# Turning the next quarter's x among the projection tiles of a hybrid decoder layer

**Profile.** One profiled execution on the slowest core, in us unless ns is written; L12 is line 12 of the kernel. 1 busy time (PEld: TensorE's weight loads), 2 busy tenths in 40 slices (PEclk: granted clock), 3 DMA queues, 4 the chain that ended last, 5 costly groups with the idle time before them and its releaser, 6 DMA issues. The chain is left out here.

```text
span 4327.5 us, 69853 instructions
## 1 busy us (share of the span) xinstructions
PE 3889.3 (90%) x26848; PEld 3184.7 (74%) x26849; DVE 2442.1 (56%) x4140; ACT 1982.9 (46%) x3138; POOL 555.3 (13%) x842
## 2 busy tenths in 40 slices
PE   7899999999988877999888876999499999999698
PEld 5687877777766646777777765999378888887587
DVE  2454554555555426777777654444576555567465
ACT  2433333343333215666656653222176555566465
POOL 0111112111121211111111112000110000001120
PEclk9999999999999988999999987999699999999799
DMA  4443443443333341000000005433388666679542
GB/s 132 135 118 96 130 110 101 121 117 88 103 95 81 81 105 37 14 13 18 18 16 18 20 15 175 135 124 103 126 330 329 233 233 233 239 296 386 191 146 92
DMA packets 512952, 557.22 MB, mean 129 GB/s; under 512 B 106285, under 2 KB 374573, under 8 KB 511629
## 3 DMA queue, kind: packets, MB, share of 16 engines
q1 hardware_dynamic: 480084, 461.10, 33.8%
q0 software_dynamic: 16416, 59.78, 3.7%
q10 hardware_dynamic: 16176, 32.55, 2.0%
HBM read 439.78 MB, written 113.57 MB: 128 GB/s over the span
## 5 line engine op out<-in xcount | busy, mean ns | idle before, releaser
L530 PE MATMUL fr_fb<-fr_hT_h,fr_w_h 128*128 128x512 f32 (+1 forms) x1312 | 531.8, 405 | 7.7 <-DVE fr_hT_r L985 6.0
L530 PE MATMUL fr_fb<-fr_hT_r,fr_w_h 128*128 128x512 f32 (+1 forms) x1312 | 529.8, 404 | 0.0
L530 PE MATMUL fr_fb<-fr_hT_h,fr_w_r 128*128 128x512 f32 (+1 forms) x1312 | 529.7, 404 | 0.0
L965 DVE TENSOR_TENSOR fr_w_r<-fr_w_raw,fr_w_h 128x1024 fp32r<-128x1024 f32 (+1 forms) x164 | 198.2, 1209 | 488.8 <-ACT fr_w_h L781 487.7
L1981 DVE TENSOR_TENSOR aq_p_lo<-aq_t_bank,aq_p_hi 128x512 fp32r<-128x512 f32 x412 | 283.1, 689 | 190.7 <-ACT aq_p_hi L1874 184.3
L1874 ACT CAST aq_p_hi<-aq_t_bank 128x512 fp32r<-128x512 f32 x412 | 238.4, 581 | 254.7 <-PE aq_t_bank L1781 247.5
L805 ACT COPY fr_zs<-fr_fb 128x512 f32<-128x512 f32 (+1 forms) x148 | 87.0, 588 | 504.8 <-PE fr_fb L530 504.4
L530 PEld LDWEIGHTS fr_fb<-fr_hT_h,fr_w_h 128*128 128x128 f32 (+1 forms) x1312 | 247.8, 189 | 71.8 <-issue 10.4
L530 PEld LDWEIGHTS fr_fb<-fr_hT_h,fr_w_r 128*128 128x128 f32 (+1 forms) x1312 | 247.7, 189 | 63.0 <-issue 11.2
L530 PEld LDWEIGHTS fr_fb<-fr_hT_r,fr_w_h 128*128 128x128 f32 (+1 forms) x1312 | 248.1, 189 | 61.5 <-issue 9.6
L134 PE MATMUL ex_gu<-wx_gate_w,ex_xT 128*128 128x512 f32 x1176 | 288.2, 401 | 4.7 <-DVE ex_xT L2737 4.7
(11 more groups left out here) (472 smaller groups left out, 8720.9 us busy)
## 6 DMA issues: line engine op xcount, KB each, us to landing
wx_raw<-in_w_exp_gate_up SPq DMA_DIRECT2D x64, 2048.0 KB, 9.3
fr_w_raw<-in_w_in SPq DMA_DIRECT2D x160, 512.0 KB, 3.9
wx_raw<-in_w_exp_down SPq DMA_DIRECT2D x32, 2048.0 KB, 9.6
s_z<-fr_zs SPq DMA_DIRECT2D x160, 256.0 KB
s_rows<-ex_y ACTq DMA_DIRECT2D x50, 512.0 KB, 4.3
mx_mg<-s_z SPq DMA_DIRECT2D x32, 512.0 KB, 7.4
fr_zc<-s_z SPq DMA_DIRECT2D x15, 903.0 KB, 6.7
sh_shared<-in_x SPq DMA_DIRECT2D x16, 512.0 KB, 5.3
```

Source lines behind the costliest of these rows:

```text
L530: ins = pe.matmul(bank[0:cols_, :], (w_h, w_h, w_r)[p][:, k, c, 0:cols_].bitcast(F32R), (hT_h, hT_r, hT_h)[p][:, c, :].bitcast(F32R), star ...
L965: dve.tensor_tensor(w_r[:, m % 2, :, 0:cols_].bitcast(F32R), w_raw[:, m % 2, :, 0:cols_], w_h[:, m % 2, :, 0:cols_], ALU.subtract).then_in ...
```

**Old kernel.**

- time, median of 3 runs: 4324.97 us (4321.24 to 4327.88)
- the profiled execution's own time: 4329.26 us
- its span: 4327.5 us
- TensorE busy: 3889.3 us, 90% of the span
- VectorE busy: 2442.1 us, 56%
- ScalarE busy: 1982.9 us, 46%
- first stage's last projection tile copied at: 1546.2 us

**Reference program.**

```python
h = _rmsnorm(x, g_mix[i])                 # x: 2048 x 1024
z = h @ w_in[i]                           # 1024 x 5144 columns
zr, zk, zv, zw, za, zg = _split(_token_shift(z[..., :RW_IN], mu_shift[i]), RW_SIZES)
...
y_rw = _rwkv7_time_mix(zr, zk, zv, zw, za, zg, ...)   # recurrence over tokens
```

**Change tried.** The turns of quarter q+1 are placed one by one behind tiles 28 to 35 of quarter q. Their transposes are copied by ScalarE back into x's own buffer `x_t`, in place of the part that was transposed. While the last tile of quarter q runs, ScalarE copies the high part of each block of features from `x_t` to `hT_h` as soon as the last tile has read that block, and VectorE subtracts it into `hT_r`. The first tile of quarter q+1 waits for each block. The first quarter is turned as before.

```diff
         self.jobs, self.tile_no, self.turn_no = [], {}, {}
+        self.jobs += [("turn", 0, i) for i in range(2 * QCH)]
         for q in range(NQ):
-            for t in range(QCH):
-                for h in range(2):
-                    self.jobs.append(("turn", q, 2 * t + h))
             for j in range(N_COLS):
                 self.jobs.append(("cols", q, j))
+                i = j - N_RW - 14
+                if q + 1 < NQ and 0 <= i < 2 * QCH:
+                    self.jobs.append(("turn", q + 1, i))
...
-        self.ended = [[n for n in range(len(self.jobs)) if a < self.first[n + 1] <= b] for a, b in self.slots]
+        done = [(self.first[n + 1] - 1, 1, n) for n in range(len(self.jobs))]
+        for q in range(1, NQ):
+            last = self.first[self.at[("cols", q - 1, N_COLS - 1)]]
+            done += [(last + 3 * c + 2, 0, (q, c)) for c in range(DC)]
+        self.done = [[(kind, what) for at, kind, what in sorted(done) if a <= at < b] for a, b in self.slots]
...
             def load_x(q, t):
-                if q:
-                    sync.wait_ge(filled, last_turn[q - 1] + 1)
+                if q == 1:
+                    sync.wait_ge(filled, last_turn[0] + 1)
+                elif q:
+                    sync.wait_ge(split_ok, DC * (q - 1))
...
                         if n - 2 in F.tile_no:
                             pe.wait_ge(tile_out, F.tiles_before(n - 2))
+                        elif F.jobs[n - 2][1] == 0:
+                            pe.wait_ge(turn_out, F.turns_before(n - 2))
                         else:
-                            pe.wait_ge(turn_out, F.turns_before(n - 2))
+                            pe.wait_ge(turn_kept, F.turns_before(n - 2) - 2 * QCH)
                     if kind == "turn":
                         pe.wait_ge(xn_ok, q * QCH + j // 2 + 1)
                     else:
-                        pe.wait_ge(turn_out, 2 * QCH * (q + 1))
+                        if n == 2 * QCH:
+                            pe.wait_ge(turn_out, 2 * QCH)
                         pe.wait_ge(wr_ok, F.tile_no[n] + 1)
+                if kind == "cols" and q and j == 0 and at_step % 3 == 0:
+                    pe.wait_ge(split_ok, DC * (q - 1) + at_step // 3 + 1)
...
+                    if kind == "cols" and j == N_COLS - 1 and q + 1 < NQ and at_step % 3 == 2:
+                        ins.then_inc(hT_read, 1)
...
                 if kind == "turn":
                     t, h = j // 2, j % 2
+                    if q:
+                        act.copy(x_t[:, t, 4 * h * P:4 * (h + 1) * P], fb[:, n % 2, :]).then_inc(turn_kept, 1)
+                        return
...
+            def split(q, c):
+                if c == 0:
+                    act.wait_ge(turn_kept, 2 * QCH * q)
+                if c + 1 < DC:
+                    act.wait_ge(hT_read, (DC - 1) * (q - 1) + c + 1)
+                else:
+                    act.wait_ge(filled, F.at[("cols", q - 1, N_COLS - 1)] + 1)
+                act.copy(hT_h[:, c, :].rearrange("p (a t) -> p a t", a=QCH).bitcast(F32R), x_t[:, :, c * P:(c + 1) * P]).then_inc(split_h, 1)
...
             def ended(n, kind, q, j):
                 if kind == "turn":
+                    if q:
+                        return
...
+            def split(q, c):
+                dve.wait_ge(split_h, DC * (q - 1) + c + 1)
+                dve.tensor_tensor(hT_r[:, c, :].rearrange("p (a t) -> p a t", a=QCH).bitcast(F32R), x_t[:, :, c * P:(c + 1) * P],
+                                  hT_h[:, c, :].rearrange("p (a t) -> p a t", a=QCH), ALU.subtract).then_inc(split_ok, 1)
```

More of the change, by code:

```diff
@@ L278, in stage_front @@
         wh_ok, wr_ok = st.sem("wh_ok"), st.sem("wr_ok")
+        turn_kept, hT_read, split_h, split_ok = (st.sem(n) for n in ("turn_kept", "hT_read", "split_h", "split_ok"))
         squares, ms_ok, roots, xn_ok = (st.sem(n) for n in ("squares", "ms_ok", "roots", "xn_ok"))
@@ L314, in stage_front, with __init__ @@
         class Slots:
-            def __init__(self, ended):
-                self.n, self.ended = 0, ended
+            def __init__(self, ended, split=None):
+                self.n, self.ended, self.split = 0, ended, split
             def __call__(self):
                 n, self.n = self.n, self.n + 1
-                for job in F.ended[n]:
-                    self.ended(job, *F.jobs[job])
+                for is_job, what in F.done[n]:
+                    if is_job:
+                        self.ended(what, *F.jobs[what])
+                    elif self.split:
+                        self.split(*what)
         def store_y(sync, c):
@@ L421, in _ @@
                 if c == NCH - 3:
-                    sync.wait_ge(filled, last_turn[NQ - 1] + 1)
+                    sync.wait_ge(split_ok, DC * (NQ - 1))
                     for a, n in enumerate(("k", "v")):
@@ L811, in ended @@
                         root(q + 1)
-            slot = Slots(ended)
+            def split(q, c):
[6 more added lines that the diff above has]
+                act.copy(hT_h[:, c, :].rearrange("p (a t) -> p a t", a=QCH).bitcast(F32R), x_t[:, :, c * P:(c + 1) * P]).then_inc(split_h, 1)
+            slot = Slots(ended, split)
             def small_gates(c):
```

**Effect.** About level: a run takes 0.27% less time than it did.

| | before | changed |
|---|---|---|
| time, median | 4324.97 us (11 runs, 4318.62 to 4329.93) | 4313.06 us (11 runs, 4307.35 to 4319.77) |
| ratio to before | | 0.9973, 95% interval 0.9964 to 0.9982 |
| the profiled execution: its time, its span | 4329.26 us, 4327.5 us | 4311.74 us, 4310.0 us |
| recurrence's output of the last chunk copied at (first stage) | 1540.8 us | 1524.6 us |

The changed kernel is 11.9 us faster, just under half of the 24 us forecast. On a second occasion it took 4311.97 us against 4327.1, 15.1 us less, ratio 0.9967 (0.9955 to 0.9979). The two profiled executions are 17.5 us apart, and 16.2 us of it lie in the first stage.

What follows compares the result with a forecast made beforehand. TensorE was taken to bound the first stage, where the change acts. From 4325.0 us, 29.7 us (15.7 idle, 14.0 low clock) were taken off and 6 us of new costs added: 4301 us, range 4286 to 4316.

Steps and rivals of the forecast that it cites:

- 15.7 us of idle time: At the three borders between quarters: TensorE idles 4.1 + 7.0 + 4.6 us, waiting for two shared banks; all of it can go.
- 14.0 us of low clock: At and behind the borders: TensorE busy time that full clock would have saved, 14.0 us, all on the path.
- 6 us of new costs: Added to the time: 2 us for VectorE and ScalarE held at the border, 4 us for late banks behind turns.
- One turn of four between two projection tiles: First stage: the transposes stay, placed as one turn of four between two projection tiles; no size of its own.
- 2 us for VectorE and ScalarE "being held" at the border: At the border: allowance for both engines doing block copies and subtractions there, which were said to fit; 2 us.
- 4 us for the banks behind turns: At 24 tiles behind turns: waiting for the copy of the tile before nearly fits; 4 us allowed in all.
- a block's copy and subtraction (1.3 us): At the border: some 1.3 us against 1.2 us of the last tile's three matmuls, so they fit.
- 0.35 us of hand-over: Behind a turn: added to the 588 ns copy of the tile before, against a turn of 1.0 us.
- The strongest way to slower: ScalarE late by 2 us at each of 24 tiles behind turns: 48 us against 29.7, 4343 us; slower by over 0.2%: 0.05.

**Why the prediction was right in its direction and wrong in its size.**

**Forecast and result.** The forecast was 4301 us, 24 us faster, from 15.7 us of idle time and 14.0 us of low clock at the borders, less 6 us of new costs. The kernel took 4313.06 us, ratio 0.9973 (0.9964 to 0.9982): faster, inside the forecast range, but by just under half. The main cause of the gain is that a turn's bank now comes free after one ScalarE copy. The step that failed is the sum of the new waits: put at 6 us, they were 16.5 us. It accounts for the larger part of what the traces lack against the forecast, 4.8 of 7.4 us, since more of the old waits went than forecast.

To tell where time went, the paragraphs below use the first ten of the recurrence's chunks after chunk 0, which hold all three borders and run the same 8666 matmuls in every kernel. They took 951.3 us in the trace before and 935.0 in the changed one, 16.3 us less.

**What brings the gain: right.** The forecast said that a row of turns starves TensorE because each bank is held by a ScalarE copy and a VectorE subtraction, and that idle time and low clock go with that. This was shown by taking it back alone. With the eight turns in a row, well away from the border, and the bank free after ScalarE's copy, the kernel took 4315.4 us; with a VectorE pass over each bank in the same row it took 4337.9 us, more than the 4327.1 of the kernel before beside it. TensorE's waits for the turns' banks rose from 4.6 to 11.8 us, and the median transpose went from 273 to 417 ns as the clock fell. The ten chunks grew by 15.5 us, all of it in the three that hold a row; the rest of the 22.5 us lies elsewhere and is not explained. Each pass costs VectorE some 0.69 us too, so this is the price of the pass with the bank held, not of the holding alone.

**What it was not.** "One turn of four between two projection tiles" was part of the forecast's picture of how TensorE stays busy. It did no measurable work: all eight turns in a row behind tile 35 gave 0.9968 (0.9956 to 0.9979) of before, one behind each of tiles 28 to 35 gave 0.9973 and 0.9967. Nor is it the row's place away from the border: with a pass of VectorE on each bank the row had that place too, and nothing was gained, though that kernel also has more work than the one before.

**Idle time: the step that failed.** The forecast let 15.7 us go and 6 us come, a net of 9.7. In the ten chunks idle time fell from 34.0 to 29.1, by 4.9 us. The waits for the turns' subtractions were 19.3 us and went altogether. But the two allowances for new waits, 2 us for VectorE and ScalarE "being held" at the border and 4 us for the banks behind turns, came to 9.9 and 6.6 us.

The larger miss is the first. TensorE's wait for the recurrence's reciprocal rose from 3.3 to 13.2 us, of which 8.6 are two waits of 4.3 us at the second and third border. I had compared a block's copy and subtraction (1.3 us) with the time in which the last tile frees a block (1.2 us), and asked only whether the next tile's blocks come in time. They did; no tile waited for one. What came late was the reciprocal, which stands behind the border's work in VectorE's program: eight subtractions, 4.90 us in a row, and the next weight tile. Its input was ready at 688.2 us and it began at 696.0. The first border lies at another place in its chunk, and had no such wait.

**The banks behind turns, 4 us: too small as well.** It was 6.6 us in 15 cases, the longest 2.1. I had set the copy's 0.59 us and 0.35 us of hand-over against a turn of 1.0 us. The 1.0 us came from a stretch in which the granted clock was 0.63; at full clock a turn takes 0.60 us. No row shows the 0.35 us: a waiting matmul starts 0.05 us after the copy's end. The strongest way to slower, 2 us at each of 24 tiles, did not come: beside the one wait of 2.1 us each was 0.6 us or less.

**Low clock, 14.0 us: right that it goes, wrong in place and somewhat in size.** Busy time weighted by the missing clock, as the forecast counted it, fell from 22.4 to 8.4 us, by 14.0. But in the three chunks with a border it fell from 16.3 to 6.7 only, since two borders still have a pause with half clock behind it; another 4.4 us came from the chunks behind the second and third border, where the clock fell before the change and fell less after it, which the forecast did not count. TensorE's busy time itself, over the same matmuls, fell by 11.4 us and not by 14.0. The Trainium skill (TensorE: Matmul & The Clock Gate, "A second HAM failure mode: psum-queue depth-cycling") tells of a kernel in which short idle times between groups of matmuls, as they go through the banks, made the clock swing between its two levels; the trace agrees, with the granted clock at 0.86, 0.65 and 0.63 in the stretches with rows of turns before the change, and median transposes of 421 ns in the second and third row in place of 272.

**Can the border's loss be had back? Not by order alone, on one chip.** With the reciprocal ahead of the second four subtractions both waits of 4.3 us are gone, and the kernel took 4312.5 us against 4312.0 for the changed one on the same chip. Idle time in the ten chunks fell by 6.1 us, busy time rose by 5.3 as the clock fell in other places. Cutting the eight subtractions down to 8 columns left 3.9 of the 4.3 us, since ScalarE's block copies then hold the same weight tile. On another chip the same reordered kernel took 4294 to 4299 us in three executions and 4310 to 4321 in four, with no changed kernel beside it, and its trace has full clock behind the third border where the other has 0.80 and 0.63. So what the repaired border is worth while the clock stays up is open.

**What stays open.** Of the 23.7 us forecast, the traces' chunks show 16.3: 4.8 us are missing in idle time and 2.6 in busy time. The medians show 11.9 us (7.8 to 15.6 by the interval) on the first occasion and 15.1 on the second. Executions of one kernel spread over 12 us, and why the first occasion's medians show some 4 us less than the traces is not shown.

**What to carry to other kernels.**

When short jobs share two banks, ask who must let go of a bank before the next job, and take the second engine out of that list: copy once, and do the split later from SBUF. Where work is moved to a border, check not only whether its reader gets it in time, but what stands behind it in each engine's program. Take a job's length from rows at the clock that it will have after the change. A wait that is taken away in a stretch full of short pauses can be paid back as low clock at the next pause, so time the kernel, and count TensorE's busy time over the same matmuls beside its idle time in each trace.

**What the runs showed of the hardware.**

- The clock can be worth more than the pauses. Of the 16.3 us that the change took from the ten chunks, 11.4 us are shorter busy time of TensorE for the same 8666 matmuls, at a higher granted clock, and 4.9 us are idle time.
- A stretch of low clock does not belong to one pause. At 804 us the changed kernel and the one with the reciprocal ahead of four subtractions both wait 2.2 to 2.3 us for the same copy; the granted clock is 1.00 in the one, 0.68 and 0.75 in the other.
- It does not belong to the program either. Behind the third border the kernel with the reciprocal moved ahead had 4.73 of 6 us busy and a granted clock of 0.80 and 0.63 in one trace, 4.71 of 6 us and 1.00 in the other.
- Half clock does not double every duration: a 128x128 transpose took 421 ns against 272.
- Removing 6.1 us of idle time left the time unchanged, 4312.5 against 4312.0 us.
